# The small fp32 products of the most loaded expert, in one group per chunk instead of three

### Which function is being tuned?

```python
def swiglu(h, w1, w3, w2):
    return (jax.nn.silu(h @ w1) * (h @ w3)) @ w2

def moe_ffn(h, router, w1, w3, w2):
    ...
    logits = (ht @ router).astype(jnp.float32)
    top_v, top_i = lax.top_k(logits, TOP_K)
    wts = jax.nn.softmax(top_v, axis=-1)
    combine = jnp.sum(jax.nn.one_hot(top_i, N_EXPERTS, dtype=jnp.float32) * wts[..., None], axis=1).astype(h.dtype)

    def expert_step(acc, p):
        e1, e3, e2, cw = p
        return acc + cw[:, None] * swiglu(ht, e1, e3, e2), None
```

### What was edited?

In pass 4 the products for the extra tokens leave the places behind each up half and stand after `wide_down` at the end of the step, both halves at once. They have semaphores of their own (`wide_up`, `wide_down`), on which the reload of the raw places waits; `w_used` now counts the split products alone. On ScalarE and VectorE the small silu and product move from their place in the step's middle to its end, behind the split of the unit after the turned columns.

```diff
             if unit_of_expert(UNIT_LIST[m - RAW_RING])[0] == WIDE:
-                wait_used(sp, UNIT_LIST[m - RAW_RING])
+                kind, chunk = UNIT_LIST[m - RAW_RING][:2]
+                sp.wait_ge(esem("wide_" + kind), chunk % FC + 1)
...
         def wide_silu(g):
 
-            wait_used(act, ("up", g, 1))
+            act.wait_ge(esem("wide_up"), g % FC + 1)
...
         def silu(g):
 
-            if g // FC == WIDE:
-                act.wait_ge(esem("wide_base"), g % FC + 1)
-            else:
-                wait_used(act, ("up", g, 1))
+            wait_used(act, ("up", g, 1))
...
                     if p == WIDE:
                         silu(up)
-                        wide_silu(up)
                         high(ahead(("up", up, 1)))
...
                 if down is not None and down != run_last(r):
                     high(ahead(("down", down)))
+                if p == WIDE:
+                    wide_silu(up)
...
                     if p == WIDE:
                         product(up)
-                        wide_product(up)
                         low(ahead(("up", up, 1)))
...
                 if down is not None and down != run_last(r):
                     low(ahead(("down", down)))
+                if p == WIDE:
+                    wide_product(up)
...
-                if p == WIDE:
-                    if i == 1:
-                        ins.then_inc(esem("wide_base"), 1)
-                    ins = wide_up(g, i)
                 ins.then_inc(esem("w_used"), 1)
 
-        def wide_up(g, i):
+        def wide_up(g):
 
             c = g % FC
-            if i == 0:
-                pe.wait_ge(esem("wide_act"), c) if c else pe.wait_ge(esem("act"), g)
-            weight = raw_place(UNIT_AT["up", g, i])
-            for k in range(4 * i, 4 * i + 4):
+            pe.wait_ge(esem("wide_act"), c) if c else pe.wait_ge(esem("act"), g)
+            for k in range(KT):
+                weight = raw_place(UNIT_AT["up", g, k // 4])
...
-            return ins
+            ins.then_inc(esem("wide_up"), 1)
...
-            if p == WIDE:
-                ins = wide_down(g)
             ins.then_inc(esem("w_used"), 1)
...
-            return ins
+            ins.then_inc(esem("wide_down"), 1)
...
                 if down is not None:
                     down_chunk(down)
+                if down is not None and down // FC == WIDE:
+                    wide_down(down)
+                if up is not None and up // FC == WIDE:
+                    wide_up(up)
```

More of the change, by code:

```diff
@@ L1315, in wide_output @@
         def wide_output():
-            wait_used(act, ("down", WIDE * FC + FC - 1))
+            act.wait_ge(esem("wide_down"), FC)
             act.activation(ey_wide[:, :], psum[:, down_bank(WIDE + 1, 0), :], ACT.Copy).then_inc(esem("wide_copied"), 1)
         def wide_silu(g):
-            wait_used(act, ("up", g, 1))
+            act.wait_ge(esem("wide_up"), g % FC + 1)
             if g % FC:
```

### What did one profiled run look like?

How to read it: one execution, slowest core, us unless ns; L and a number is a source line. 1 busy time by engine, 2 the same in 40 slices (tenths; PEclk the granted TensorE clock), 3 DMA queues, 4 the chain that set the end, 5 groups by cost and what they waited for, 6 DMA issues and landing times.

```text
span 1865.8 us, 26095 instructions
## 1 busy us (share of the span) xinstructions
PE 1772.5 (95%) x10238; PEld 1448.0 (78%) x10238; DVE 1263.3 (68%) x1549; ACT 992.5 (53%) x1327; POOL 53.0 (3%) x40
## 2 busy tenths in 40 slices
PE   6999797999999999999688999999999999999996
PEld 4877576988888887977577888888887777788885
DVE  3336545677677434526557999898976668798987
ACT  4426534622222224517447777777765557676765
POOL 0000000000000000000000150001000000000000
PEclk9999987999999999999887999999999999999998
DMA  8411071244467321311035999898976669898995
GB/s 320 167 46 68 14 250 54 91 181 176 162 251 268 141 107 68 122 68 68 1 114 181 346 384 363 341 365 340 365 268 248 246 229 370 316 373 338 361 362 203
DMA packets 56833, 407.55 MB, mean 218 GB/s; under 512 B 6322, under 2 KB 6450, under 8 KB 7808
## 3 DMA queue, kind: packets, MB, share of 16 engines
q1 hardware_dynamic: 56128, 404.38, 57.7%
q0 software_dynamic: 288, 0.79, 0.1%
q10 hardware_dynamic: 288, 0.63, 0.1%
HBM read 404.73 MB, written 1.05 MB: 217 GB/s over the span
## 4 chain that ended last, share of the span: by engine, by line
PE 88%; DVE 6%; ACT 4%; issue 1%; DMA 1%; SPq 0%; POOL 0%; DVEq 0%; ACTq 0%
PE psum L2134 72%; PE psum L2622 2%; DVE w_lo L1456 1%; PE psum L2712 1%; PE psum L2724 1%; PE psum L2333 1%; PE psum L2677 1%; PE psum L2427 1%; DMA raw<-units 1%; PE psum L2433 1%; PE psum L2160 1%; DVE states L1669 1%; PE psum L2151 1%; PE psum L2355 1%; ACT xn L946 1%
## 5 line engine op out<-in xcount | busy, mean ns | idle before, releaser
L1921 DVE TENSOR_TENSOR w_lo<-raw,w_hi 128x2048 fp32r<-128x2048 f32 x122 | 278.9, 2290 | 62.7 <-ACT w_hi L1285 62.2
L1285 ACT ACTIVATE w_hi<-raw 128x2048 fp32r<-128x2048 f32 x122 | 234.0, 1919 | 111.5 <-PE psum L2134 80.9
L1456 DVE TENSOR_TENSOR w_lo<-raw,w_hi 128x1024 fp32r<-128x1024 f32 x130 | 153.1, 1220 | 163.9 <-ACT w_hi L911 163.5
L2134 PE MATMUL psum<-act_hi,w_hi 128*128 128x512 f32 (+1 forms) x608 | 221.0, 364 | 2.8 <-DVE w_lo L1456 2.8
L2134 PE MATMUL psum<-act_hi,w_lo 128*128 128x512 f32 (+1 forms) x608 | 218.9, 360 | 0.0
L2134 PE MATMUL psum<-act_lo,w_hi 128*128 128x512 f32 (+1 forms) x608 | 218.7, 360 | 0.0
L911 ACT ACTIVATE w_hi<-raw 128x1024 fp32r<-128x1024 f32 x130 | 130.3, 1053 | 161.8 <-DMA raw<-units 87.4
L2134 PE MATMUL psum<-w_hi,xt_hi 128*128 128x512 f32 x528 | 208.8, 396 | 0.0
L1921 DVE TENSOR_TENSOR w_lo<-raw_more,w_hi 128x2048 fp32r<-128x2048 f32 x79 | 180.7, 2290 | 40.3 <-ACT w_hi L1285 39.9
L2134 PE MATMUL psum<-w_hi,xt_lo 128*128 128x512 f32 x528 | 206.7, 391 | 0.0
L2134 PE MATMUL psum<-w_lo,xt_hi 128*128 128x512 f32 x528 | 206.6, 391 | 0.0
(11 more groups left out here) (350 smaller groups left out, 3398.6 us busy)
## 6 DMA issues: line engine op xcount, KB each, us to landing
raw<-units SPq DMA_DIRECT2D x275, 1024.0 KB, 4.9
raw_more<-units SPq DMA_DIRECT2D x107, 1024.0 KB, 5.2
X<-ctx_in SPq DMA_DIRECT2D x1, 1024.0 KB, 8.8
X<-x_in SPq DMA_DIRECT2D x1, 1024.0 KB, 10.8
out<-X SPq DMA_DIRECT2D x2, 512.0 KB, 2.8
const<-const_in ACTq DMA_DIRECT2D x1, 524.0 KB, 7.7
rope<-rope_in POOLq DMA_DIRECT2D x2, 256.0 KB, 5.3
wsm<-wsm_in SPq DMA_DIRECT2D x1, 384.0 KB, 7.8
```

What stands on the lines that cost most here:

```text
L1285: act.activation(w_place(m)[0], raw_place(m), ACT.Copy).then_inc(esem("w_high"), 1)
L1456: ins = dve.tensor_tensor(w_lo[:, w_slot(i), part], raw[:, i % RING, part], w_hi[:, w_slot(i), part].bitcast(F32), ALU.subtract)
L1921: dve.tensor_tensor(lo, raw_place(m), hi.bitcast(F32), ALU.subtract).then_inc(esem("w_ready"), 1)
L2134: ins = pe.matmul(dst, lhs(a), rhs(b), start=first and n == 0, stop=last and n == 2)
```

### How fast was the old version?

| | before |
|---|---|
| median of 3 launches (lowest, highest) | 1870.34 us (1867.86, 1872.07) |
| the profiled execution's own time | 1867.63 us |
| its span | 1865.8 us |
| PE busy | 1772.5 us (95% of the span) |
| DVE busy | 1263.3 us (68%) |
| ACT busy | 992.5 us (53%) |
| share of the chain that ended last | PE 88%, DVE 6%, ACT 4% |
| the loads of 1 MB, issue to landing, median | 4.9 us (raw), 5.2 us (raw_more) |

### What was expected?

The prediction took TensorE, never standing still, to bound pass 4 at 12.9 us a step; 5.7 us more in ten steps and about 6 in the eleventh, about 63 us, gave 1933 us, 8 times in 10 between 1903 and 1958.

### Did it help?

New time over old: 1.0477, so slower.

| | before | changed |
|---|---|---|
| median of 4 launches (lowest, highest) | 1869.97 us (1867.86, 1872.07) | 1957.36 us (1957.05, 1965.09) |
| span of the profiled execution | 1865.8 us | 1955.7 us |
| granted clock over the span | 0.969 | 0.947 |

The changed kernel is slower: 1.0477 times the time of the kernel before, 95% interval 1.0449 to 1.0506, some 87 us.

A forecast was written before the change was run, and what follows sets the result against it.

The forecast's parts named there:

- the granted clock: Pass 4: if idle gaps lower TensorE's clock, the time is more than 1933 us, up to 1960 us; not in the sum.
- the start of pass 5: Eleventh step, behind pass 4's last chunk: only the turn and the down products wait, about 6 us more.
- The switches saved: Pass 4: one round trip fewer per chunk between the two product kinds, at most 0.5 us, 5 or 6 over 11 chunks.
- The late load and the path behind it: Pass 4: loads start at step's end T; small silu and product come at T+12.6, the step ends at T+18.6 us.
- Nothing beyond: After pass 4: loads have 2 MB or more of slack before the next pass, so no further loss is expected.
- 57 us for the ten steps and 6 for the eleventh: Pass 4: 5.7 us more than 12.9 in each of ten steps, about 6 us in the eleventh; sum about 63 us.

### Why was the prediction right in its direction and 24 us short?

The prediction said 1933 us (1903 to 1958) for a measured 1957.36, which is at the edge of the range: 1.0477 times the 1870.34 us that it started from is 1959.6 us, just above it. The direction and the path were right; the granted clock, which the sum left out, and the start of pass 5 are what it missed.

The main cause of the measured slowdown is that the reload of the weight places starts too late. The small products for the extra tokens read the unsplit weights, and as one group at the step's end they hold both up halves until then. With the same group and the same order of the small operations, but small products that read a tile at rest, so that a place was free as soon as it was split, the kernel took 1865.48 us, 0.9988 times the kernel before, in place of 1.0477 times. What makes the late reload so dear is where the other parts stand. With the late reload alone in the kernel before it cost 30 us (1896.3). With the group at the step's end as well it cost 62 us (1928.68). The small up products, 1.8 us a step, then follow the wait instead of filling it, and over ten steps TensorE stood still for 38.2 us instead of 16.8; what it lost to the lower clock rose from 7.1 to 22.2 us, and about 6 us of switches were saved. The small silu and product behind the split of one more unit make up the rest, 25 us by the medians and 28 by the ratios.

- **The switches saved** were put at no more than 0.5 us a chunk, for one round trip between small and full products. With the reload out of the way a step took 12.29 us instead of 12.94, so 0.65. The size is near, but the count was not: three groups of small products a step became one, so two trips went, at about 0.3 us each.
- **The late load and the path behind it** were right, to within a us. From a step's end to the end of the small product was put at 12.6 us. In the step looked at it was 11.9: the small products ended at 1447.84, the load was issued at 1448.05, and the small product ran from 1459.52 for 0.21 us. A step was put at 18.6 us. Without what the clock cost the down products it took 18.5 on average (207.65 us for ten steps, less 22.6) and 18.2 in the step looked at. The averages agree so closely in part by luck, as the first and the last of the ten steps were longer (21.9 and 21.1 us), with loads of 7 us.
- **The granted clock was left out of the sum.** This is the step that failed: the prediction took 2.9 us for the down products behind a wait, and named the clock only as a way to up to 1960 us. In each of the ten steps the clock was down behind the wait: 0.50 to 0.54 over the down products of nine, where 0.50 is TensorE's 1.2 GHz level, and 0.60 in the tenth. 12 down products took 4.7 to 5.4 us instead of 2.95. That is 22.6 us in all. The kernel before showed clocks of 0.50, 0.83 and 0.61 in stretches of 15 us where TensorE was busy for 6.34, 9.46 and 12.75 of them, and 1.00 through pass 4, where it never stood still; a forecast that it would stand still 6 us in every step should have carried the clock in its sum. The Trainium skill, "TensorE: Matmul & The Clock Gate", section "HAM oscillation — how this bites in real kernels", describes a matmul loop that waits for its next load in every tile and starts each tile at the low clock. By that rule each step would lose clock anew, and the trace agrees: ten of ten groups ran slow.

The first two of those stretches of the kernel before, and then its pass 4 (PEclk is the third number from the end):

```profile
930.00:945.00 15.00, 6.34 (x60) 4.90 (x56) 7.16 (x10) 6.43 (x12) 0.00 (x0) 0.50 0.33 115
975.00:990.00 15.00, 9.46 (x69) 7.87 (x68) 8.54 (x16) 9.05 (x25) 0.00 (x0) 0.83 0.29 109
...
1395.00:1560.00 165.00, 165.00 (x1397) 119.18 (x1396) 108.44 (x86) 92.06 (x96) 1.88 (x2) 1.00 0.67 245
```

- **The start of pass 5 was sized too small.** The prediction let only the turn and the down products wait there, for about 6 us. It was 14.4: TensorE stood still for 12.17 us ahead of the first up products, as they write the PSUM bank that the last small product still had to read, and those products, the first 24, took 7.84 us instead of 5.68 (clock 0.71). With the two banks swapped for the later passes the stretch was 6.1 us shorter.
- **Nothing beyond** was right: from the first scatter of the extra tokens to the end the two kernels take 290.7 and 291.8 us (1575.1 to 1865.8, 1663.9 to 1955.7).

The forecast of 57 us for the ten steps and 6 for the eleventh, with the clock's 22.6 and the 8.4 missing at pass 5, makes 94 us, beside the 92.9 that the traces differ by from the rank copy to that scatter.

### What carries over to other kernels?

Before a reader of a buffer is moved later, ask which load waits for that buffer, and when the data of that load are needed: with five places and three units a step, holding a place to the step's end left one 1 MB load, its two-part split and a transpose no time before their use. Grouping small work saves switches (0.65 us a step here), but its place in the order of all engines counts for more: the same small up products, 1.8 us a step, fill a wait when they stand ahead of it and add to the step when they stand behind it. Where a forecast puts a wait of several us ahead of TensorE's work, read the clock behind waits in the trace at hand and price the next products at it.

### What did the hardware show that was not expected?

- The clock fell and came back within each 20.65 us step. It was 1.00 in the up products, 0.65 in a stretch of 6.70 us that held 1.07 us of TensorE work, 0.50 in the 5.40 us of down products behind it, and 0.99 in the 2.90 us of small products after them. In the changed kernel TensorE waited twice in a step (4.03 and 1.62 us in that one). With the small silu and product put back it waited once, 3.75 us on average (37.5 us in ten waits), and the clock still fell: 12 down products took 4.27 to 5.42 us.
- The load that the chain passes through behind a step's end took 4.70 to 4.94 us from issue to landing in eight of the ten steps, and 6.98 and 7.26 in the first and the last. A mean DMA share of 0.39 over the ten steps (0.69 before) looks like room to spare, but it is a mean over bursts: the share was 0.79 in the 5.45 us behind the issue, 0.53 in the next 6.70, and 0.02 in the 5.40 of down products. What the late release cost was the start of the load, and none of these runs made the load itself shorter.
